# Lifting the cap on weight chunks under way in the last feed-forward layer of an eight-core decoder trunk

### What is the reference?

```python
def conv_glu_ffn(x, w_up, conv_w, conv_b, w_down):
    gu = causal_dwconv(x @ w_up, conv_w, conv_b)
    g, u = jnp.split(gu, 2, axis=-1)
    return (jax.nn.silu(g) * u) @ w_down

for l in range(DEPTH):                       # DEPTH = 2
    m = attn_pool_mixer(x, ...) if l % 2 == 0 else short_conv_mixer(x, ...)
    x = layer_norm(DN_ALPHA * x + m, mix_ln_g[l], mix_ln_b[l])
    f = conv_glu_ffn(x, ffn_w_up[l], ffn_conv_w[l], ffn_conv_b[l], ffn_w_down[l])
    x = layer_norm(DN_ALPHA * x + f, ffn_ln_g[l], ffn_ln_b[l])
```

### Which lines change?

Loads 46 to 139 keep the rule of four under way. From load 140, the first chunk of the fourth block of the second feed-forward layer, the wait for the load four places earlier is gone. What remains there is the wait for a free buffer of the ring. It concerns the last 54 of the 194 loads.

```diff
-FREE = FIRST["up0"] + 16
+FREE, FREE_AGAIN = FIRST["up0"] + 16, FIRST["up1"] + 12
...
             def load(c):
                 src = stream[OFFSET[c]:OFFSET[c] + P * WIDTH[c]].rearrange("(p n) -> p n", p=P)
-                if ISSUE[c] >= FREE:
+                if FREE <= ISSUE[c] < FREE_AGAIN:
 
                     was = LOADS[ISSUE[c] - FLIGHT]
```

### What does the profiler show before the change?

One profiled execution on the slowest core, in us unless ns is written; L12 is line 12 of the kernel. 1 busy time (PEld: TensorE's weight loads), 2 busy tenths in 40 slices (PEclk: granted clock), 3 DMA queues, 4 the chain that ended last, 5 costly groups with the idle time before them and its releaser, 6 DMA issues.

```text
span 345.3 us, 11937 instructions; the slowest of 8 cores (336.3 to 345.3 us)
## 1 busy us (share of the span) xinstructions
PE 300.5 (87%) x5424; PEld 228.1 (66%) x5424; DVE 109.9 (32%) x403; ACT 60.6 (18%) x171; POOL 3.6 (1%) x15
## 2 busy tenths in 40 slices
PE   4999899998579889999999699768799889968981
PEld 1444674446579856666639689768789866757780
DVE  0030264540023754222232216611024753422333
ACT  1000113331010162111122100210000243211311
POOL 1000000000000000000000000000000000000000
PEclk9999999999995998888888876886686889999996
DMA  6999999999999999999999999999999999999301
GB/s 206 311 342 339 335 307 323 342 332 316 313 322 342 268 322 336 293 340 311 331 318 334 300 319 307 296 298 319 340 313 313 316 346 316 324 314 328 117 4 30
DMA packets 29619, 102.59 MB, mean 297 GB/s; under 512 B 4352, under 2 KB 4480, under 8 KB 29568
## 3 DMA queue, kind: packets, MB, share of 16 engines
q1 hardware_dynamic: 29568, 101.82, 91.2%
HBM read 101.55 MB, written 0.26 MB: 295 GB/s over the span
## 4 chain that ended last, share of the span: by engine, by line
PE 63%; issue 28%; DVE 4%; ACT 1%; DMA 1%; POOLq 0%; POOL 0%; SPq 0%; ACTq 0%
PE ps L650 32%; PE ps L672 9%; PE ps L718 8%; PE ps L793 5%; PE ps L799 3%; PE ps L824 1%; PE ps L692 1%; DMA raw<-stream 1%; PE ps L825 1%; ACT v L380 1%; PE ps L703 1%; PE ps L754 1%; DVE x L546 1%; DVE v L568 1%; DVE v L584 1%
## 5 line engine op out<-in xcount | busy, mean ns | idle before, releaser
L650 PEld LDWEIGHTS ps<-x,raw 128*64 128x64 f32 x2816 | 98.1, 151 | 27.8 <-issue 22.7
L650 PE MATMUL ps<-x,raw 128*64 128x66 f32 (+2 forms) x2816 | 100.7, 238 | 15.5 <-issue 15.3
L650 PE MATMUL ps<-h,raw 128*64 128x70 f32 (+3 forms) x896 | 32.5, 239 | 9.3 <-issue 8.6
L650 PE MATMUL ps<-pt,raw 128*64 128x72 f32 (+2 forms) x768 | 36.7, 272 | 2.7 <-issue 2.5
L584 DVE SCALAR_TENSOR_TENSOR v<-ps,table,v 128x68 f32<-128x68 f32 (+1 forms) x72 | 15.6, 280 | 73.0 <-ACT v L380 73.0
L650 PEld LDWEIGHTS ps<-h,raw 128*64 128x64 f32 x896 | 31.4, 152 | 10.0 <-issue 9.9
L380 ACT ACTIVATE v<-ps,table 128x68 f32<-128x68 f32 (+1 forms) x72 | 23.3, 405 | 77.4 <-PE ps L650 69.3
L650 PEld LDWEIGHTS ps<-pt,raw 128*64 128x64 f32 x768 | 34.4, 179 | 3.8 <-issue 3.3
L672 PE MATMUL ps<-xt,raw 128*128 128x512 f32 x64 | 30.8, 647 | 5.2 <-DMA raw<-stream 5.2
L793 PE MATMUL ps<-raw,h 128*64 128x512 f32 x128 | 33.7, 650 | 0.7 <-DVE h L596 0.7
L718 PE MATMUL ps<-raw,xt 128*128 128x512 f32 x64 | 28.4, 596 | 0.0
(11 more groups left out here) (98 smaller groups left out, 176.9 us busy)
## 6 DMA issues: line engine op xcount, KB each, us to landing
raw<-stream SPq DMA_DIRECT2D x187, 512.0 KB, 6.8
xt<-stream SPq DMA_DIRECT2D x3, 512.0 KB, 8.8
xt<-stream SPq DMA_DIRECT2D x2, 256.0 KB, 3.8
raw<-stream SPq DMA_DIRECT2D x2, 256.0 KB, 4.7
own<-own_in SPq DMA_DIRECT2D x1, 344.0 KB, 12.8
wpool<-wpool_in SPq DMA_DIRECT2D x1, 256.0 KB, 17.0
out<-x SPq DMA_DIRECT2D x2, 128.0 KB, 2.1
table<-table_in SPq DMA_DIRECT2D x1, 228.0 KB, 16.8
```

Of the source, the lines that this page charges most:

```text
L650: made = pe.matmul(dst[half:half + HALF, j * step:j * step + n], raw[:, SLOT[c], at + j * P + half:at + j * P + half + HALF], moving, star ...
```

### What were the times without the change?

| what | value |
|---|---|
| time, median of 3 | 349.88 us (344.86 to 362.8) |
| the profiled execution's own time | 347.11 us |
| its span, slowest core (7) | 345.3 us |
| spans of all cores | 336.3 to 345.3 us |
| PE busy | 300.5 us (87%) |
| mean DMA rate of a core | 297 GB/s |
| instruction queue q8 | 43 packets, 0.70 MB |

### What did the forecast say?

The prediction took late instruction fetches, not weights, to halt TensorE in the last feed-forward layer. From 349.9 us it took 1.5 us for a saved fetch and added 2 us for delayed fetches: 350 us, range 343 to 360 us.

### Did it help?

New time over old: 1.0225, so slower.

| | kernel before | with the change |
|---|---|---|
| time, median | 348.83 us (10 runs) | 355.87 us (9 runs) |
| ratio, 95% interval | 1 | 1.0225 (1.0165 to 1.0284) |
| the profiled execution's own time | 347.11 us | 355.25 us |
| spans of the eight cores | 336.3 to 345.3 us | 342.0 to 353.3 us |
| PE busy, slowest core | 300.5 us | 301.0 us |

The change costs time beyond the noise; whether the loss is over 2% the interval leaves open. TensorE works as long as before, so the time is new idle time.

A forecast was written before the change was run, and what follows sets the result against it.

The forecast's parts named there:

- TensorE waits for instructions, not for weights.: Last feed-forward layer: TensorE is halted by late instruction fetches, 19.2 us in 14 pieces, while its weights landed before use.
- Direct gain zero.: Last 54 loads: TensorE waits for none of the sooner end of the stream, so removing SyncE's waits gains nothing directly.
- The stream ends about 3 us sooner, and one late fetch is saved, 1 to 2 us.: Last 54 loads: rate rises from 97.1% to 100.6%; at most one fetch late in the block loop finds engines free.
- Instructions take turns with weights, a few tenths of a microsecond in each of nine fetches, 1 to 3 us.: Last feed-forward layer: a queue of 10 to 18 chunks in place of four delays some nine instruction fetches, 1 to 3 us.
- The sum: Whole kernel: gain and cost nearly cancel, 349.9 - 1.5 + 2 = 350 us.
- The strongest rival, that instructions queue behind all weights under way.: Last feed-forward layer: each of nine 2 us idle pieces grows by 3 us or more, 375 us or longer; no own chance.

### Why the prediction held in its range and missed the size of two terms

**The main cause.** The change lets many weight loads queue at once, and that makes TensorE's instructions late. They come in pages of 16 KB, 256 instructions each, over a DMA queue of their own on the same 16 DMA engines as the weights (TensorE's 10,848 instructions in 42 or 43 packets). Between 228 and 285 us a page starts every 7.03 us in place of 6.34 (mean of the cores). From TensorE's 3400th to its 5200th matmul record, which is 14 pages, it needs 94.2 us in place of 88.7. These 5.5 us are nearly all of the 6.0 us by which the last matmul moves (mean of the cores, 334.9 to 340.8 us). The slowest core moves by 8.0 us (its span from 345.3 to 353.3) with pages every 7.21 us, and the median time rose from 348.83 to 355.87 us. PE's idle time with no named releaser rose from 15.3 to 19.3 us between 228 and 315 us (mean of the cores), and from 12.6 to 22.5 us on the slowest core of each kernel. Most of these idle pieces end about 2.4 us after an instruction page starts to move. With the last 54 loads cut to an eighth of their bytes the kernel took 335.82 us against 351.77 and the pages came every 4.95 us, so it is the weight traffic that holds the pages back. The page's own packet takes no longer (0.94 and 0.96 us); the delay lies before it starts. Whether it waits there for its turn on a DMA engine, or for something else that the traffic of all eight cores slows down, no run separates.

**"TensorE waits for instructions, not for weights."** This held. From 228 us on no core of either kernel shows a wait of TensorE for a weight DMA.

**"Direct gain zero."** This held. SyncE's last load went out about 13 us earlier (303.1 against 316.1 us, mean of the cores), but in the kernel before 15 to 20 landed chunks already lay unused ahead of TensorE at 290 us (cores 0 and 7, counted from bytes landed and matmuls done), so it had no use for more.

**"The stream ends about 3 us sooner, and one late fetch is saved, 1 to 2 us."** This missed. The rate from 240 to 300 us did rise from 319 to 329 GB/s per core, but the last weights landed at 321.2 us against 321.9. No fetch was seen to be saved by it, so the term is about 0 in place of -1.5 us.

**"Instructions take turns with weights, a few tenths of a microsecond in each of nine fetches, 1 to 3 us."** This is the step that failed by its size. All 14 pages from record 3400 to 5200 stand in the path and not only nine, and together they cost 5.5 us, 0.4 us each in the mean. The cost is not even: from record 3400 to 4400 the change loses 4.7 us (53.9 in place of 49.2 us), 0.6 us for each of eight pages; by record 5000 it has lost 6.3 us, and over the last 200 records, behind the end of its stream at 321 us, it wins 0.8 us back. The queue was also shorter than the 10 to 18 chunks that were foreseen: 9.1 were unfinished at a time, and a load landed 13.9 us after its issue on the slowest core in place of 19. The order of the sizes, a few tenths of a microsecond to a page, was right.

**The sum.** With 5.5 in place of 2, and 0 in place of -1.5, the prediction's start of 349.9 us gives 355.4, and 355.87 was measured. Part of that closeness is luck: the start was a median of three executions, and from the 348.83 us of ten the sum is 354.3. The measured time lies 6 us from the forecast of 350 and inside the range because the range was wide. No change was forecast, and the loss was 2.25% (1.65 to 2.84%), at the border between "within 2%" (given 0.62) and "slower by over 2%" (given 0.26).

**The strongest rival, that instructions queue behind all weights under way.** It would have cost 25 us or more. It fell: about three times as many chunks were unfinished (9.1 against 2.7) and a page came only 0.7 us later. With at most eight loads under way from load 140 on, 6.3 were unfinished and pages came every 7.05 us, the same as with no cap. The Trainium skill, "DMA: Bandwidth & Descriptors", section "Queues, rings and completion order", says that each engine goes round its queues packet by packet. By that rule a page waits for its turn and not for the whole backlog; the saturation between no cap and eight agrees, though no trace shows the turns themselves.

**Not the ring.** A rival was that the loss comes from SyncE waiting for TensorE to free buffers. With at most eight loads under way these waits fell from 54 to 31 us and the pages stayed at 7.05 us. With no cap from the first load on they were 184 us on the slowest core, and between 228 and 285 us the pages came every 6.72 us, sooner than with the change. **Not the clock.** From 228 to 285 us the slowest core was granted 0.76 before and 0.81 after, both a mix of the two levels 1.2 and 2.4 GHz. Before, pages came every 6.29 us on a core at 1.00 and every 6.46 us on one at 0.76, so the clock moves their pace far less than the change does.

**What stays open.** On another chip the change took 356.62 us against 353.63, ratio 1.0027 (0.9984 to 1.0071). Its pages came every 7.09 us, as late as elsewhere, but in the longest of its ten executions (360.25 us), the only one profiled. Its stream ran at 306 GB/s per core from 100 to 220 us, where the cap still holds, against 317 for the kernel before in the first measurement. A stream that limits the kernel before on that chip would explain it and was not shown. On a further chip at 317 GB/s the loss came back (ratio 1.02, 1.0121 to 1.028; pages every 6.47 us before and 7.00 us with the change).

### What carries over to other kernels?

When a kernel of many short instructions streams data on the same DMA engines, count its own instruction packets: idle pieces that come every 256 instructions with no named releaser are likely late pages (check them against the starts of the instruction packets), and more transfers under way may lengthen them, here up to six unfinished. A cap on transfers under way is then a trade between late pages and a starved stream: four is the best of those tried here (with two 382.38 us, with three 361.88, with eight 355.8, with none from load 140 on 355.87, with none at all 358.65, each against a kernel before of 348.8 to 353.6 us on its chip). Before forecasting "off the critical path" for a transfer that comes early, ask what else uses its engines, and charge the cost to every page of the stretch.

### What did the runs show of the hardware?

The pace of instruction pages follows the number of 512 KB loads that are unfinished at a time, and levels off at about six (an estimate from the rows below). In means of the cores, unfinished from 240 to 300 us and pages from 228 to 285 us:

```
under way at most                   unfinished   a page every
two                                 1.3          5.39 us
three (another chip)                1.9          5.92 us
four (two runs)                     2.7          6.34, 6.47 us
none from the first load on         4.1          6.72 us
eight                               6.3          7.05 us
none from load 140 on (three runs)  9.0 to 9.9   7.00 to 7.09 us
```

How busy the DMA engines are tells less. From 228 to 285 us they were busy with weights for 74% of the time with two under way, 93% with three, 98% with four, 97% with no cap from the first load on (there SyncE waits for the full ring), and 99% with eight or with no cap from load 140 on. Without a cap from the first load on, pages are later than with four, at a lower share.

TensorE's clock hardly moves that pace: 6.29 us at a granted clock of 1.00 and 6.46 us at 0.76, on two cores of one execution.

The stream itself needed four under way to stay ahead of TensorE: with three it moved 265 GB/s per core from 240 to 300 us and with two 223, against 319 with four and 329 with none.

The same two kernels stood 2.25%, 2.0% and 0.3% apart in three measurements, in which the capped streams ran at 317, 317 and 306 GB/s per core.
